# Sample states of a Mamba-2 decoder layer: from one sequence at a time on VectorE to one head group at a time on four engines

**Trace summary.** The page is one execution under the profiler, slowest core; times in us unless marked ns, Lnnn a source line. Parts: engine busy times, 40 slices in busy tenths (PEclk is TensorE's granted clock), DMA queues, the critical chain, the costliest instruction groups (busy, mean ns, idle before and its releaser), DMA issues.

```text
span 1384.5 us, 16456 instructions
## 1 busy us (share of the span) xinstructions
PE 1267.4 (92%) x6346; PEld 567.2 (41%) x6346; DVE 439.0 (32%) x1211; ACT 286.3 (21%) x665; POOL 90.9 (7%) x117
## 2 busy tenths in 40 slices
PE   4899997269987999999999999999999999999995
PEld 3688886255443333333333333333333333333332
DVE  2665549876264211112111111111211112111117
ACT  1322244844011111011110111101111011111101
POOL 1000017551001000000000000000000000000000
PEclk9999999589997999999999999999999999999998
DMA  9968698752745999999999999999999999999992
GB/s 313 365 244 290 245 310 297 258 193 81 259 181 188 425 427 428 429 428 429 428 429 428 429 429 428 429 427 429 429 428 429 428 428 428 428 429 428 430 428 94
DMA packets 70698, 500.24 MB, mean 361 GB/s; under 512 B 6027, under 2 KB 25227, under 8 KB 44898
## 3 DMA queue, kind: packets, MB, share of 16 engines
q1 hardware_dynamic: 63942, 483.11, 84.6%
q0 software_dynamic: 4384, 15.18, 3.5%
q10 hardware_dynamic: 2340, 1.54, 0.4%
HBM read 488.86 MB, written 11.28 MB: 361 GB/s over the span
## 4 chain that ended last, share of the span: by engine, by line
PE 65%; DMA 23%; DVE 7%; issue 2%; SPq 1%; ACT 1%; DVEq 0%; ACTq 0%
PE PGU L829 32%; PE PS L829 28%; DMA BIG<-in_moe_w_gate_up 18%; DMA U<-bc_d 3%; PE PGU L1173 2%; DMA BIG<-in_ada_w 1%; DVE PS L1389 1%; PE PS L864 1%; PE PS L1195 1%; DVE U L1384 1%; DMA out_new_ssm_sample<-U 1%; ACT U L808 1%; PE PS L1147 1%; DVE BIG L1384 1%; SPq L298 1%
## 5 line engine op out<-in xcount | busy, mean ns | idle before, releaser
L829 PE MATMUL PGU<-BIG,SZr 128*64 128x512 f32 (+1 forms) x2112 | 483.7, 596 | 16.2 <-DMA BIG<-in_moe_w_gate_up 16.0
L829 PEld LDWEIGHTS PGU<-BIG,SZr 128*64 128x64 f32 (+1 forms) x2112 | 152.8, 138 | 334.5 <-issue 301.8
L829 PE MATMUL PS<-BIG,U 128*64 128x512 f32 (+1 forms) x1088 | 233.9, 577 | 6.7 <-DVE U L1432 3.2
L1601 DVE TENSOR_SCALAR SZr<-PGU 128x512 f32<-128x512 f32 x32 | 22.1, 692 | 590.9 <-PE PGU L829 590.9
L829 PEld LDWEIGHTS PS<-BIG,U 128*64 128x64 f32 x1088 | 74.8, 137 | 141.5 <-issue 132.0
L785 ACT COPY SZr<-PS 64x512 f32<-64x512 f32 x64 | 37.1, 580 | 378.2 <-PE PS L1147 275.8
L829 PE MATMUL PS<-XBr,U 128*64 128x512 f32 (+1 forms) x460 | 103.2, 560 | 0.9 <-DVE U L1554 0.9
L829 PE MATMUL PS<-U,BIG 128*128 128x264 f32 (+1 forms) x448 | 94.5, 370 | 1.5 <-ACT SZr L672 1.5
L1590 DVE TENSOR_TENSOR XBr<-XBr,PS 128x512 f32<-128x512 f32 x64 | 41.1, 684 | 163.8 <-PE PS L829 163.8
L804 ACT ACTIVATE SZr<-SZr 128x512 f32<-128x512 f32 x32 | 20.2, 630 | 336.5 <-DVE SZr L1601 336.5
L829 PE MATMUL PGU<-U,BIG 128*128 128x264 f32 x384 | 88.2, 388 | 0.2 <-ACT SZr L672 0.2
(11 more groups left out here) (296 smaller groups left out, 971.0 us busy)
## 6 DMA issues: line engine op xcount, KB each, us to landing
BIG<-in_moe_w_gate_up SPq DMA_DIRECT2D x128, 2048.0 KB, 22.4
BIG<-in_moe_w_down SPq DMA_DIRECT2D x64, 2048.0 KB, 21.1
BIG<-in_ada_w SPq DMA_DIRECT2D x5, 4096.0 KB, 14.0
BIG<-in_ssd_w_in SPq DMA_DIRECT2D x5, 4096.0 KB, 20.0
U<-bc_d SPq DMA_DIRECT2D x8, 1024.0 KB, 7.9
BIG<-in_ssd_w_out SPq DMA_DIRECT2D x2, 4096.0 KB, 14.4
U<-in_state_ssm SPq DMA_DIRECT2D x10, 512.0 KB, 8.2
out_new_ssm_sample<-U POOLq DMA_DIRECT2D x10, 512.0 KB, 5.6
```

The costliest lines, as they stand in the source:

```text
L829: return t_.matmul(out, lhsT, rhs, start=start, stop=stop)
L1601: v.tensor_scalar(gg, flat[:, 0::2], LIMIT, None, ALU.min).then_inc(S["d_g"], 1)
```

**Old kernel.**

- median of 3 runs: 1387.48 us (1383.99 to 1388.75)
- the profiled execution's own time: 1386.21 us
- its span in the profile: 1384.5 us
- PE, DVE, ACT, POOL busy: 92%, 32%, 21%, 7%
- HBM read, written: 488.86 MB, 11.28 MB

**Task.**

```python
zxbcdt = h @ ssd_w_in                     # 1024 -> 2048 (z) + 4096 (x, B, C) + 32 (dt)
xbc = silu(conv4(xbc) + b)                # x: 2048 = 32 heads * 64; B, C: 8 groups * 128
dt = softplus(dt_raw + bias); A = -exp(A_log)
# one step of a sample s, head h of group g (4 heads per group):
state[s, h] = exp(dt * A) * state[s, h] + outer(dt * x[s, h], B[s, g])    # 64 x 128, an output
y[s, h] = state[s, h] @ C[s, g] + D[h] * x[s, h]
# prompt: the chunked form of the same, 2 chunks of 128 tokens, from a zero state
out = (rmsnorm_by_group(y * silu(z)) * norm_w) @ ssd_w_out
# then 32 experts, 4 per token: 402.7 MB of weights, all read
```

**Patch.** An item is now one head group of four samples (two blocks of 128 rows, four samples each), again 512 KB, 16 items in six buffers. The items are spread over the projection: ScalarE scales them after chunks 19 to 41, TensorE makes the outer products after chunks 21 to 41, and VectorE adds items 0 to 4 between convolutions. The outer product is four matmuls with 32 rows each, in the four row groups of the array: x, placed by sample and turned, against B spread into a block diagonal by GpSimd. VectorE adds it from PSUM in two operations of 512 columns. GpSimd multiplies by C (128x1024) into one buffer `Pr`, and VectorE sums that in one operation. `Pr`, the spread B and one state buffer take the place of the tile of x, so x is loaded once more for the residual. The projection's chunks go through two PSUM banks instead of four. Each item has two loads and two stores of 256 KB. Four evacuations of turned tokens go from ScalarE to VectorE, and the differences of the first prompt chunk are one operation per group instead of four.

```diff
-NSLOT = 5
+NSLOT = 6
+SLOT = [0, 1, 2, 3, 0, 1, 2, 3, 4, 5, 0, 1, 2, 3, 4, 5]
+TURN_AT = {20: 0, 24: 1, 28: 2, 32: 3, 34: 4, 36: 5, 38: 6, 40: 7}
+OUTER_AT = {21: 0, 25: 1, 29: 2, 33: 3, 35: 4, 37: 5, 39: 6, 41: 7}
+SCALE_AT = {19: 0, 20: 1, 22: 2, 23: 3, 27: 4, 29: 5, 31: 6, 33: 7, 34: 8, 35: 9, 36: 10, 37: 11, 38: 12, 39: 13,
+            40: 14, 41: 15}
@@ SyncE
+                if u == 9:
+                    load_b(0)
+                    load_c(0)
+                    load_c(1)
+                    load_b(1)
+                if u == 10:
+                    load_state(4)
+                if u == 11:
+                    load_state(5)
+                    load_b(2)
+                    load_c(2)
+                    load_state(6)
...
+                    load_b(4)
+                    load_state(9)
                 if u >= 3:
                     used(sp, u - 3)
@@ GpSimd
+            def spread_b(j):
+                wait("ld_brow", 64 * (j + 1))
...
+                g.tensor_tensor(Bd[j % 2].rearrange("p (s n) -> p s n", s=4),
+                                Brow.unsqueeze(1).to_broadcast([P, 4, P]),
+                                smask[:].unsqueeze(2).to_broadcast([P, 4, P]), ALU.mult).then_inc(S["bd_ok"], 1)
+            def state_item(i):
+                j, q = divmod(i, 2)
+                r = SLOT[i]
+                wait("s_added", i + 1)
+                for m in range(2):
+                    rows = slice(256 * j + P * m, 256 * j + P * m + P)
+                    g.dma_start(state_out[4 * q:4 * q + 4, rows, :].rearrange("s p n -> p s n"), SR[r][:, m, :, :])\
+                     .then_inc(st_s[r], 16)
...
+                if i >= 1:
+                    wait("red_ok", i)
+                g.tensor_tensor(Pr.rearrange("p (c f) -> p c f", c=2), SR[r].rearrange("p c s n -> p c (s n)"),
+                                Cb[j % 2][:, 4 * q:4 * q + 4, :].rearrange("p s n -> p (s n)").unsqueeze(1)
+                                .to_broadcast([P, 2, 512]), ALU.mult).then_inc(S["prod_ok"], 1)
@@ ScalarE
+                for m in range(2):
+                    for s in range(4):
+                        ins = a.mul(SR[r][:, m, s, :], SR[r][:, m, s, :],
+                                    DDc[:, 2 * j + m, 1, 4 * q + s:4 * q + s + 1])
@@ TensorE
+            def outer(j):
+                wait("xT_ok", j + 1)
+                wait("bd_ok", j + 1)
...
+                else:
+                    wait("s_added", 2 * j)
+                for q in range(2):
+                    for m in range(2):
+                        rows = slice(64 * m + 32 * q, 64 * m + 32 * q + 32)
+                        i = t_.matmul(PS[(2, 6)[q] + m], XTj[rows, :], Bd[j % 2][rows, :], start=True, stop=True,
+                                      tile_position=(64 * m + 32 * q, 0))
+                i.then_inc(S["outer_ps"], 1)
-                        if n >= 4:
-                            wait("chunk_evac", n - 3)
+                        if n >= 2:
+                            wait("chunk_evac", n - 1)
...
+            wait("s_added", NITEM)
             cb(0)
@@ VectorE
+            def add_outer(i):
+                j, q = divmod(i, 2)
+                wait("s_scaled", i + 1)
+                wait("outer_ps", j + 1)
+                for m in range(2):
+                    half = SR[SLOT[i]][:, m, :, :].rearrange("p s n -> p (s n)")
+                    ins = v.tensor_tensor(half, half, PS[(2, 6)[q] + m], ALU.add)
+                ins.then_inc(S["s_added"], 1)
+            def sum_states(i):
+                j, q = divmod(i, 2)
+                wait("prod_ok", i + 1)
+                v.tensor_reduce(yS[:, 2 * j:2 * j + 2, 4 * q:4 * q + 4],
+                                Pr.rearrange("p (c s n) -> p c s n", c=2, s=4), AX.X, ALU.add)\
+                 .then_inc(S["red_ok"], 1)
...
+                if n in (24, 26, 28, 30):
+                    add_outer(n // 2 - 11)
+                    sum_states(n // 2 - 12)
...
+            for i in range(6, NITEM):
+                if i % 2 == 0 and i < 14:
+                    place_x(i // 2 + 1)
+                add_outer(i)
+                sum_states(i - 1)
+            sum_states(15)
...
-                for c in range(8):
-                    i = v.scalar_tensor_tensor(SR[j % NSLOT][:, c, :], BCb[s % 2][:, cc // 2, :], xdtS[:, cc, s:s + 1],
-                                               SR[j % NSLOT][:, c, :], ALU.mult, ALU.add)
-                for c in range(8):
-                    i = v.tensor_tensor_reduce(junkp[c // 4][:, P * (c % 4):P * (c % 4) + P], SR[j % NSLOT][:, c, :],
-                                               BCb[s % 2][:, 8 + cc // 2, :], 1.0, 0.0, ALU.mult, ALU.add,
-                                               yS[:, cc, s:s + 1])
```

More of the change, by code:

```diff
@@ L40 @@
 CH = 128
-NSLOT = 5
+NSLOT = 6
+NITEM = 16
+SLOT = [0, 1, 2, 3, 0, 1, 2, 3, 4, 5, 0, 1, 2, 3, 4, 5]
+LAST_USE = [max(i for i in range(NITEM) if SLOT[i] == r) for r in range(NSLOT)]
+TURN_AT = {20: 0, 24: 1, 28: 2, 32: 3, 34: 4, 36: 5, 38: 6, 40: 7}
+OUTER_AT = {21: 0, 25: 1, 29: 2, 33: 3, 35: 4, 37: 5, 39: 6, 41: 7}
+SCALE_AT = {19: 0, 20: 1, 22: 2, 23: 3, 27: 4, 29: 5, 31: 6, 33: 7, 34: 8, 35: 9, 36: 10, 37: 11, 38: 12, 39: 13,
+            40: 14, 41: 15}
 NE = 32
@@ L108, in build @@
         HI = U[0:24, 4908:4908 + CDIM]
-        BCb = [U[:, 7980:7980 + 2048].rearrange("p (j n) -> p j n", n=P),
-               U[:, 2112:2112 + 2048].rearrange("p (j n) -> p j n", n=P)]
+        Cb = [U[:, 7980 + D * i:7980 + D * i + D].rearrange("p (s n) -> p s n", n=P) for i in range(2)]
+        Brow = U[:, 10284:10412]
         TT = sb("TT", [P, 4, 11, 8])
@@ L148, in build @@
         diagD = [U[:, o:o + 1024].rearrange("p (c l) -> p c l", c=8) for o in (5932, 6956)]
-        SR = [v.rearrange("p (c n) -> p c n", n=P) for v in
-              (U[:, 4908:5932], U[:, 5932:6956], U[:, 6956:7980], BF[:, 4096:5120], BF[:, 5120:6144])]
+        SR = [v.rearrange("p (c s n) -> p c s n", c=2, s=4) for v in
+              (U[:, 4908:5932], U[:, 5932:6956], U[:, 6956:7980], XT[:, 2, :], BF[:, 4096:5120], BF[:, 5120:6144])]
+        Bd = [XT[:, 0, 512 * i:512 * i + 512] for i in range(2)]
+        Pr = XT[:, 1, :]
         TLs = U[0:88, 4160:4672].rearrange("p (u f) -> p u f", u=4)
@@ L224, in build @@
         st_s = [sem(f"st_s{i}") for i in range(NSLOT)]
-        ld_bcb = [sem(f"ld_bcb{i}") for i in range(2)]
+        ld_cb = [sem(f"ld_cb{i}") for i in range(2)]
         gu_ld = [sem(f"gu_ld{i}") for i in range(4)]
@@ L272, in _, with load_b, load_c, load_state @@
             sp.dma_start(XT[0:NS, 2, :], io["x_sample"][:, 0, :]).then_inc(S["ld_x"], 16)
-            def load_bcb(s):
-                if s == 0:
+            def load_b(j):
+                if j == 0:
                     wait("s_bcd", 16)
[L278 to L290, removed]
+                else:
+                    wait("bd_ok", j)
+                for g in range(4):
+                    sp.dma_start(Brow[32 * g:32 * g + NS, :], bc_rows[:, j, :]).then_inc(S["ld_brow"], 16)
+            def load_c(j):
+                if j >= 2:
+                    wait("prod_ok", 2 * j - 2)
+                src = bass.AP(tensor=bc_d.tensor, offset=(GROUPS + j) * P, ap=[[0, P], [16 * P, NS], [1, P]])
+                sp.dma_start(Cb[j % 2], src).then_inc(ld_cb[j % 2], 16)
+            def load_state(i):
+                j, q = divmod(i, 2)
+                r = SLOT[i]
+                if i == 0:
+                    wait("prm_ps", 3)
+                if r == 3:
+                    wait("xn_ok", 3)
+                if r >= 4:
+                    used(sp, 9)
+                if uses(i):
+                    last = max(m for m in range(i) if SLOT[m] == r)
+                    wait("prod_ok", last + 1)
+                    sp.wait_ge(st_s[r], 32 * uses(i))
+                for m in range(2):
+                    rows = slice(256 * j + P * m, 256 * j + P * m + P)
+                    sp.dma_start(SR[r][:, m, :, :], state_rows[4 * q:4 * q + 4, rows, :].rearrange("s p n -> p s n"))\
+                      .then_inc(ld_s[r], 16)
             for u, (kind, col) in enumerate(UNITS):
@@ L302, in _ @@
                 if u == 8:
-                    wait("hist_ps", 1)
-                    for j in range(3):
-                        load_state(j)
+                    for i in range(4):
+                        load_state(i)
+                if u == 9:
[10 more added lines that the diff above has]
+                    load_state(6)
+                    load_b(3)
+                    load_state(7)
+                    load_c(3)
+                    load_state(8)
+                    load_b(4)
+                    load_state(9)
                 if u >= 3:
@@ L325, in _ @@
                   .then_inc(ld_w[u % 3], 16)
[L326 to L335, removed]
+            for i in range(10, NITEM):
+                load_state(i)
+                if i % 2 == 0:
+                    load_c(i // 2 - 1)
```

(142 more changed lines are left out.)

178 lines of the change are left out of this document (97 added, 81 removed).

**Effect.** The edit cost 4.2% of the run time.

The changed kernel takes 1444.07 us (median, 1443.32 to 1448.3) against 1388.11 us before: 1.0415 times as long (95% interval 1.0396 to 1.0434), 56 us slower. The forecast was 1333 us, 55 us faster.

The account below looks back on a forecast made before the run. Before the scan, B and C loads, VectorE's operations and stores were taken to bound the kernel; projection's end at 218 us plus 12 us of turned tokens starts the scan near 231, not 285.5 us: 1387.5 - 54 = 1333 us, range 1311 to 1358.

Parts of the forecast that it names:

- GpSimd sets the pace of an item, 5 to 7 us with all that lies between: Sample items: GpSimd slowest, two store issues plus product 4 to 4.5 us, 5 to 7 us with B's spreading and scan's differences.
- item 5 was counted as done near 145 us: Sample items under the projection: with item 5 near 145 us, ten more end the samples near 208 us.
- small waits: TensorE in the projection: small waits for B rows and late weights behind state loads; projection's end put at 218 us.
- The last eight chunks end near 202 us; TensorE is stretched from 200 to 220 us: Projection from 173.7 us before the change: 16 matmul pairs need 7.1 us, ending near 202 us unheld; TensorE stretched 200-220 us.
- TensorE gets 5 to 20 us more, and turned tokens 12 us: Projection and after: 32 more matmuls cost TensorE 5 to 20 us; turned tokens, formerly hidden in idle time, follow, 12 us.
- The strongest way to a slower end: in-order queues, 60 us of stalls, 1395 us: Projection: program-order waits on TensorE and SyncE stall it and queue weights behind states, some 60 us, 1395 us; slower: 0.04.

**Why the prediction was wrong.**

**The main cause of the measured outcome** is the shape of one load. The changed kernel reads the C rows of a head group for eight samples as eight pieces of 512 bytes that lie 8 KB apart in DRAM, into all 128 partitions. This 512 KB broadcast never landed in under 14.6 us (median 16.9), and B rows, states and weights are issued on the same queue behind it. With nothing changed but the place of the rows in DRAM (B and C ordered by group, the same 512-byte pieces 640 bytes apart) it landed in 3.6 us at best, 6.5 us in the median, and the kernel took 1403.9 us instead of 1444.1 us: 40 of the 56 us. It is the C rows that count: with the B rows loaded once on both sides, the new order took the time from 1442.4 to 1398.9 us. That the change loses even without this, 1403.9 against 1388.1 us, is because the work that it moves under the projection uses up nearly all of the time that it was to win (below).

**"GpSimd sets the pace of an item, 5 to 7 us with all that lies between": wrong step, and the larger miss.** The durations were right (product 2.36 us, two store issues 1.54 us, 3.9 us together; the forecast's own figures add up to 3.7 to 4.2 us, not to its 4 to 4.5), but transfers set the pace. From the first store at 170.9 us to the last sum at 335 us the changed kernel takes 164 us for 16 items, 10 us each. With only a quarter of the product and of the sum left it still took 1445.5 us. The start was wrong too: item 5 was counted as done near 145 us, but the first outer product began at 147.4 us, and at 147.6 us in a kernel with almost no sample transfers left. The forecast's sum had no term for the broadcasts of B and C except "small waits": their old form, whole samples of 8 KB in a piece (1 MB in 7.9 us in the median), was counted as taken off, and the new form was not priced at all.

**"The last eight chunks end near 202 us; TensorE is stretched from 200 to 220 us": wrong step.** At 173.7 us not eight but sixteen chunks and an adaLN unit were left. TensorE was busy with hardly a gap until 237 us, at 0.22 us per recorded matmul, which are 91 in 20 us. The row from 200 to 220 us, which was read as a stretched engine, holds 93 records at a granted clock of 1.00: an engine at full rate. Between the end of the projection and the scan lay 285.5 - 237 = 48.5 us, not 84 us, and some of that was already used for turned tokens.

**"TensorE gets 5 to 20 us more, and turned tokens 12 us": right in size, but they use up the whole gain.** In the kernel with B and C loaded once and every state buffer loaded and stored once, so almost without sample transfers, the projection ended at 269.5 us and the scan began at 283.1 us, against 285.5 us. It took 1384.8 us, 0.2% less than before. Of the 48.5 us, 32.5 us went into a longer projection (10.1 us of outer products, 12.7 us of waits in front of them and of the turns of x, 6.7 us lost ahead of chunk 16, some 3 us of slower chunks behind the waits) and 13.6 us passed until the tokens were turned. Even if these waits and the slower chunks were won as well, the time would be some 1369 us (an estimate: 1384.8 - 12.7 - 3), so the forecast of 1333 us was out of reach.

**"The strongest way to a slower end: in-order queues, 60 us of stalls, 1395 us": close to what happened, at 4%.** TensorE waited for B in front of an outer product for up to 23.95 us with the projection behind it, and from chunk 16 to the end of the projection it stood idle for 64.3 us in all, so the size of the stalls was right. The time was 49 us above 1395 us because the stalls were set against a gain that was not there. The projection ended 97.7 us later than before (334.7 against 237.0 us): 6.4 us ahead of chunk 16, the 64.3 us of idle time, 13.8 us of outer products and some 13 us of slower chunks, in a stretch with a mean granted clock of 0.85 against 1.00 before. Turning the tokens took 13.9 us more. The source of the stalls was named only in part: B rows, buffers and stores, but not the C broadcasts, and with the B rows loaded once the time was still 1442.4 us. The chance was far too small.

**The rest, by what each run took away.** 16 of the 56 us are left with the C rows side by side (1404.0 us). From there, loading B once took off 5 us (1398.9). With B once and six of the eight C loads left out, the time was 1394.2 us. That kernel still has the C rows 8 KB apart and its eight runs spread from 1390.3 to 1400.2 us, so this step of 5 us lies within the spread of its runs. Loading and storing each state buffer once took off a further 9 us (1384.8). These prices hold in this order: with the C rows still 8 KB apart, loading B once took off 2 us (1442.4), because the wait moved to the C rows. That the distance, and not the size of the piece, is slow is shown. Why 8 KB is slow stays open: no run kept the old order of rows with a distance a little off 8 KB, so whether the power of two or the mere width matters is not known.

**The pieces and their distance, beside the Trainium skill.** "DMA: Bandwidth & Descriptors" of the Trainium skill, section "Specifications", gives 512 bytes as the smallest transfer at line rate. The pieces here have just that size. With 640 bytes from one to the next they landed as fast as pieces of 4 KB, 3.6 us at best for 512 KB in both, which agrees; 8 KB apart they took 14.6 us at best. The same page of the Trainium skill, in "Latency and other measured facts", has the copy rate fall for rows at large power-of-two distances and advises padding or laying the rows out contiguously. The distances measured there are of 512 KiB and more, between partitions; here 8 KB within a partition's read went with a factor of four, and laying the rows together removed it. Its section "Issuing engines are not separate DMA queues" says that loads issued by different engines run on the same DMA engines, and that spreading them saves only the time of issuing. With the B rows issued by GpSimd the kernel took 1444.4 us, against 1444.1 us, which agrees.

**What to carry to other kernels.**

Before moving work under a busy engine, count that engine's remaining instructions: busy time divided by instructions tells a stretched engine from one at full rate. Here only the time in which TensorE was idle could be won, and the moved work used up most of it. Price every new load in the form in which it will be read, not by its bytes: when a loop is turned from rows to columns of a table in DRAM, turn the table with it. Here that took no further operation and was worth 40 us. When removing one wait moves the time by nothing, look for the wait that took its place before the theory of the queue is dropped: here it moved from the B rows to the C rows.

**What the runs showed of the hardware.**

- The same 512 KB broadcast in the same 1024 pieces of 512 bytes landed in 14.6 us at best with its eight rows 8 KB apart, and in 3.6 us with them 640 bytes apart. Pieces of 4 KB were no quicker than the near pieces of 512 bytes (3.6 us at best, 1404.0 against 1403.9 us).
- The issue of a load can occupy its queue for long: one C broadcast took SyncE 11.53 us to issue, where the median is 0.50 us. This is not the slow form's alone: with the rows 640 bytes apart the longest issue of a C broadcast was still 8.0 us. What makes an issue long was not tried.
- Four matmuls of 32 rows in four row groups (eight records of 32x512) took 1.14 us together at a granted clock of 1.00 (2.4 GHz). The projection's chunks need 0.22 us for a record of 264 columns, so eight records of 512 columns one after another would take some 3.4 us (an estimate from that rate): the row groups overlap. Behind 23.95 us of idle time, at a granted clock of 0.50 (1.2 GHz), the same four took 2.09 us. In the kernel with B and C loaded once and each state buffer loaded and stored once, the eight outer products cost 10.1 us.
- A wait costs more than its own length: behind those 23.95 us the next chunk took 5.94 us, at a mean granted clock of 0.63, where a chunk takes 3.83 us behind a short wait. Over its last 32 chunks the changed kernel lost some 13 us in this way (an estimate from the durations of its chunks), beside the 64.3 us of the waits themselves.
